# Sliding-mask load behind a later tile, query weights loaded in column parts, key copies in halves, and three joints of the projection in another order

## The chip, the cores and the metric

The kernel runs on 8 cores of one Trainium2 chip. All of them run the same program on their own share of the work, and the time of a run is that of the slowest core, in device microseconds. A core has TensorE for matrix products (PE in the profile), VectorE (DVE), ScalarE (ACT), GpSimd (POOL) and SyncE (SP, which here only issues transfers), each with its own queue of instructions, and 16 DMA engines. Cores 0 to 3 are on one die and 4 to 7 on the other.

## The reference

One decoder layer over 2048 rows of width 1024: a joint input projection, two groups of attention heads, an output projection and a gated feed-forward net, with two normalisations.

```python
def hybrid_layer(x, positions, w_in, b_in, ...):
    (dq, dk, dv, iq, iw, ik, nq, kcm, vcm, ksl, vsl, kwn, vwn, ng) = split_columns(x @ w_in + b_in)
    # rotary on the first quarter of each head of dq, dk, iq, ik, nq, kcm, ksl, kwn
    o_dsa = dsa_mixer(dq, dk, dv, iq, iw, ik)   # index = sum(iw * relu(iq . ik)), softmax over the top 256 keys
    o_nsa = nsa_mixer(nq, ...)                  # compressed keys, 8 chosen blocks of 64, window of 512, summed by gates
    mixed = concatenate([group_rms(o_dsa), group_rms(o_nsa)]) * mix_gain
    h = layer_norm(ALPHA * x + mixed @ w_out, ln1_g, ln1_b)
    return layer_norm(ALPHA * h + (silu(h @ w_gate) * (h @ w_up)) @ w_down, ln2_g, ln2_b)
```

## The kernel before

Each core answers for 256 of the rows as queries (two tiles, T = 0 and 1) and projects the keys and values of all 2048 rows itself. Every fp32 operand is split into a rounded high part (ACT copies it) and the rest (DVE subtracts), and each product is three matmuls: high by high, high by low, low by high. The order of work on each engine is written out by hand, and engines meet at semaphores. There are three phases: projection (here up to about 265 us), attention, and output projection with the feed-forward net. All edits but one lie in the projection.

**Queries.** For k = 0 to 7 (128 rows of the contraction each), SP loads x and the query weights of that k (L307, L308), ACT makes the high parts (L608, L614), DVE the low ones (L807, L811), and PE multiplies (L465): 18 matmuls a k, 2 tiles by 3 column groups (512, 512, 288) by 3. PE waits once a k, for both low parts. Positions and frequencies for the rotary angles are loaded behind k = 0 (L310, L311).

**Keys and values.** PE's `project` (L491) takes x tiles n = 0 to 15 by the key weights (480 columns, 24 matmuls a tile) and then n = 16 to 31 by the value weights (448). A tile n needs `low_x(n)` (DVE, L815, after ACT's `high_x`, L618) and a free one of two banks, which for keys DVE's `take` (L849) empties. POOL rotates the keys; `split_high` and `split_low` (L650 to 652, L854 to 858) split them, PE's `turn_keys` (L538) transposes them, and ACT's `evacuate` (L658 to 660) copies them out. The queries are turned likewise by `fill` (L527) and taken by `take_fill` (L841). PE calls `turn_keys(n - 2)` behind `project(n)`; tiles 16 and 17 are interleaved. Index scores (L475) are put between a tile's k steps; ACT rectifies them (`rectify`, L666) and DVE adds them up (`add_index`, L874 to 880).

**x tiles.** `load_x(n)` waits until tile n - 3 has been projected. Between the loads of tiles 22 to 26 SP issues the sliding-window mask `a_win` and four pieces of 512 KB of the compression net's weights (`c_w_raw`):

```python
load_x(n)
if n == TILES + 6:
    sp.wait_ge(relu_done, len(jobs))
    sp.wait_ge(search_set[1], 1)
    sp.dma_start(win[:, :], ...).then_inc(win_ld, 16)
```

`search_set[1]` is DVE's, behind the additions of all index scores (L887 to 894). The mask's first reader is DVE's `early_maximum(0)` (L906), which stands behind `low_x(24)` and ahead of DVE's evacuation of tile 23; it reads the scores of PE's `early_scan` (L507), two of which stand in each of tiles 23 to 30 (k = 3 and k = 6). They share two banks, so the third scan needs the first maximum done.

**End of the phase.** PE's `hidden` (L565) is the compression net; its last part (1, 0) needs small operands that POOL makes (`pads`, L403 and L405), and ahead of those POOL issues the second copies of key heads 2 and 3 (`augment_keys`, L409 and L410: k_t and a constant half, 512 KB each). The attention's first scores (L1485) need them.

Of the kernel before, what the change touches and what calls it, by code (L numbers as in the profile page):

```python
# [18 lines left out]
F32 = mybir.dt.float32  # L19
# [142 lines left out]
def projection_phase(block, sem, ap, mem, banks, keep, shared):  # L162
# [12 lines left out]
    win_ld, masks_ld, k_1_ld, aug_set, aug_turned, aug_out, inner_done, cmp_done, hid_full, v_done, ones_set = (  # L175
        shared[k] for k in ("win_ld", "masks_ld", "k_1_ld", "aug_set", "aug_turned", "aug_out", "inner_done", "cmp_done", "hid_full", "v_done", "ones_set"))
# [49 lines left out]
    FILL_BANKS = (0, 1, 2, 7, 5, 6)  # L226
    FILLS = 6
# [40 lines left out]
    wq_ld, w_ld = ([sem(f"{name}{k}") for k in range(KT)] for name in ("q_w_ld", "p_w_ld"))  # L268
# [14 lines left out]
    vec, own_pool = sem("p_vec"), sem("p_pool_own")  # L283

# [67 lines left out]
    @block.gpsimd  # L352
    def _(pool):
# [53 lines left out]
        def augment_keys(i):  # L407
            own_rows, aug_rows = (slice(HEAD, P), slice(0, HEAD)) if i < 4 else (slice(0, HEAD), slice(HEAD, P))
            pool.dma_start(k_1[i][own_rows, :], k_t[own_rows, i]).then_inc(k_1_ld[i], 16)  # L409
            pool.dma_start(k_1[i][aug_rows, :], ap["consts"][aug_rows, CCOL["aug"]:CONST_COLS]).then_inc(k_1_ld[i], 16)  # L410
# [35 lines left out]
        augment_keys(2)  # L446
        augment_keys(3)
# [10 lines left out]
    def _(pe):  # L458
        def project_queries(k, T):
            if T == 0:  # L460
                pe.wait_ge(xq_lo_done, k + 1)
                pe.wait_ge(wq_lo_done, k + 1)
            for c, (lo, hi) in enumerate(QB):
                for i, (xs, ws, slot) in enumerate(((xq_hi, wq_hi, k % WQ_RING), (xq_hi, wq_lo, k), (xq_lo, wq_hi, k % WQ_RING))):
                    mm = pe.matmul(banks[Q_BANKS[T][c]][:, 0:hi - lo], xs[:, k, T * P:(T + 1) * P], ws[:, slot, lo:hi],  # L465
                                   start=(k == 0 and i == 0), stop=(k == KT - 1 and i == 2))
# [113 lines left out]
        turn_keys(0)  # L580
        turn_keys(1)
        for n in range(4, TILES):
            project((n,))
# [21 lines left out]
    def _(act):  # L605
# [4 lines left out]
        def high_wq(k):  # L610
            act.wait_ge(wq_ld[k], 32)
# [97 lines left out]
        for n in range(4, TILES):  # L709
# [4 lines left out]
            for r in mine[:2]:  # L714
                rectify(r)
            if n == TILES - 1:
                high_wv(0)
                high_x(n + 2)
                high_wv(1)
            for r in mine[2:]:  # L720
                rectify(r)
        high_wv(2)
        split_high(TILES - 2)
# [44 lines left out]
    def _(dve):  # L768
# [40 lines left out]
        def low_wq(k):  # L809
            dve.wait_ge(wq_hi_done, k + 1)  # L810
# [18 lines left out]
        def query_low(T):  # L829
            dve.wait_ge(q_hi_done, 2 * (T + 1))  # L830
            dve.tensor_tensor(iqs[:, T, :, 2:4], zq[:, T, IQ_AT:IW_AT].rearrange("p (h d) -> p h d", d=IDX_DIM).unsqueeze(2).broadcast_to([P, IDX_HEADS, 2, IDX_DIM]),
                              iqs[:, T, :, 0:2].bitcast(F32), ALU.subtract).then_inc(q_lo_done, 1)

# [131 lines left out]
        dve.wait_ge(bias_k_ld, 32)  # L965
        query_low(0)
        low_x(2)
        take(0)
        take(1)
# [10 lines left out]
        split_low(1)  # L980
        for n in range(FILLS + 1, 2 * FILLS, 2):
            take_fill(n)
        own.settle()
        dve.wait_ge(search_ld, 32)
        take(3)
        for n in range(4, TILES):
# [5 lines left out]
            for r in mine[:2]:  # L992
                add_index(r)
            if n == TILES - 1:
                low_wv(0)
                low_x(n + 2)
                low_wv(1)
            for r in mine[2:]:
                if r == mine[-1] and n == TILES - 1:
                    take(TILES - 1)  # L1000
                add_index(r)
        low_wv(2)
        split_low(TILES - 2)
        for k in range(3, 6):
            low_wv(k)
# [266 lines left out]
EARLY_PIECES = 3  # L1272
EARLY_GROUPS = ((QT - 1, 1), (0, 0), (0, 1))
# [15 lines left out]
def attention_phase(block, sem, ap, mem, banks, keep, shared, block_values, take_block_values, first_mixing, mix, w_ld, gain_ld, mix_done):  # L1289
# [11 lines left out]
    win_ld, masks_ld, k_1_ld, aug_set, aug_turned, aug_out, inner_done, cmp_done, hid_full, v_done, ones_set = (  # L1301
        shared[k] for k in ("win_ld", "masks_ld", "k_1_ld", "aug_set", "aug_turned", "aug_out", "inner_done", "cmp_done", "hid_full", "v_done", "ones_set"))
# [122 lines left out]
    def _(pe):  # L1425
# [36 lines left out]
        def score(s):  # L1462
            n, span, par, q0, q1 = steps[s]
            kind, T, g = quads[n]
            if s == plan.first[n]:
# [7 lines left out]
                if kind != "C":  # L1473
                    pe.wait_ge(k_1_ld[key_head(kind, g)], 32)
# [79 lines left out]
    def _(act):  # L1554
# [29 lines left out]
        for s in range(L):  # L1584
# [22 lines left out]
            if s in w_at:  # L1607
                act.wait_ge(w_ld[w_at[s]], 16)
# [229 lines left out]
def mixing_ffn_phase(block, sem, ap, mem, bank, keep, shared, plan, mix, loaded, done, out):  # L1838
# [173 lines left out]
    def _(act):  # L2012
        def high_w(i):
            act.wait_ge(w_ld[i % LO_RING], 16 * (i // LO_RING + 1))
# [113 lines left out]
def layer(nc, ap, out):  # L2128

    mem = Memory(nc)  # L2130
    with ExitStack() as whole:
# [30 lines left out]
        shared = {k: sem(f"s_{k}") for k in ("win_ld", "masks_ld", "aug_set", "aug_turned", "aug_out", "inner_done", "cmp_done", "hid_full", "v_done", "ones_set", "ident_set", "st_done", "pv_done", "acc_done", "fin_done", "rows_lo")}  # L2162
        shared["k_1_ld"] = [sem(f"s_k_1_ld{i}") for i in range(K_HEADS)]
        mix = mixing_operands(mem)
        f_w_ld, gain_ld, x_ld, rows_ld = [sem(f"f_w_ld{b}") for b in range(LO_RING)], sem("f_gain_ld"), sem("f_x_ld"), sem("f_rows_ld")
# [59 lines left out]
```

## Time and profile before

| what | us |
|---|---|
| three runs | 717.41, 732.06, 717.53 (median 717.53) |
| profiled execution | 720.15 |
| its span on the slowest core, core 5 | 718.3 |
| the other seven cores' spans | 708.7 to 713.6 |
| PE busy on core 5 | 668.9 |

The span runs from a core's first to its last instruction; 1.85 us of the profiled execution lie outside it. The cores do not meet during the program, so only the longest span counts.

### The profile page before, as it was taken

What the parts mean: (1) busy time and instruction counts of PE and PEld (TensorE: products, weight loads), DVE (VectorE), ACT (ScalarE), POOL (GpSimd) and SP (SyncE); (2) the same over time, 40 slices, a digit from 0 to 9 for tenths busy, and PEclk for the clock granted to TensorE, in tenths of its full rate; (3) what the DMA queues carried; (4) which work ended last, traced back from release to release, by engine and by line L of the source; (5) the groups of instructions that cost most, each with busy time, mean ns of one, the idle gap of its engine ahead of it and who ended that gap; (6) DMA issues with size and microseconds to landing.
All of it is one profiled execution on the core that took longest, in us unless ns stands there. A gap on an engine that the chain in (4) does not pass through costs nothing.

```text
span 718.3 us, 9281 instructions; the slowest of 8 cores (708.7 to 718.3 us)
## 1 busy us (share of the span) xinstructions
PE 668.9 (93%) x3202; PEld 513.5 (71%) x3202; DVE 446.4 (62%) x819; ACT 360.4 (50%) x581; POOL 144.6 (20%) x371
## 2 busy tenths in 40 slices
PE   4999999989779998999999999999979999999993
PEld 3888888878669996666455665458768888888882
DVE  3867488895558667688518997155844545464426
ACT  3735577774156345976795333564242434334320
POOL 0057455650023222222223200101000000000001
PEclk9999999999979999999999999999999999999997
DMA  8923122262452239000000084003754445545001
GB/s 251 298 95 116 59 89 76 72 180 90 124 162 93 70 69 222 10 2 2 1 0 2 1 271 172 1 12 164 292 181 171 175 176 175 187 177 200 22 1 59
DMA packets 23423, 81.21 MB, mean 113 GB/s; under 512 B 3280, under 2 KB 11216, under 8 KB 18000
## 3 DMA queue, kind: packets, MB, share of 16 engines
q1 hardware_dynamic: 22576, 75.37, 30.9%
q0 software_dynamic: 800, 5.24, 3.8%
q8 instruction: 26, 0.43, 0.2%
q14 instruction: 21, 0.17, 0.1%
HBM read 76.93 MB, written 1.05 MB: 109 GB/s over the span
## 4 chain that ended last, share of the span: by engine, by line
PE 81%; DVE 7%; DMA 5%; ACT 3%; POOL 2%; issue 2%; POOLq 0%; SPq 0%; DVEq 0%; ACTq 0%
PE bank L491 17%; PE bank L1934 15%; PE bank L1509 11%; PE bank L2005 8%; PE bank L465 4%; PE bank L1450 4%; PE bank L1497 3%; PE bank L1485 3%; PE bank L1953 3%; DMA p_x_raw<-in_x_tiles 2%; PE bank L1496 2%; PE bank L538 1%; PE bank L475 1%; DMA a_k<-in_consts 1%; DVE p_x_lo L815 1%
## 5 line engine op out<-in xcount | busy, mean ns | idle before, releaser
L2063 DVE TENSOR_TENSOR f_w_lo<-f_w_raw,f_w_hi 128x2048 fp32r<-128x2048 f32 x33 | 75.5, 2292 | 84.5 <-ACT f_w_hi L2017 84.4
L2017 ACT ACTIVATE f_w_hi<-f_w_raw 128x2048 fp32r<-128x2048 f32 x33 | 63.0, 1916 | 97.0 <-PE bank L1934 68.6
L491 PE MATMUL bank<-p_w_hi,p_x_hi 128*128 128x480 f32 (+1 forms) x256 | 98.2, 384 | 12.3 <-DVE p_x_lo L815 9.0
L1509 PE MATMUL bank<-a_p,v_all 128*65 128x512 f32 (+3 forms) x272 | 102.5, 460 | 0.0
L1567 ACT ACTIVATE a_p<-bank 128x512 f32<-128x512 f32 (+3 forms) x140 | 64.1, 466 | 69.4 <-PE bank L1497 68.8
L491 PE MATMUL bank<-p_w_hi,p_x_lo 128*128 128x480 f32 (+1 forms) x256 | 96.2, 376 | 0.0
L491 PE MATMUL bank<-p_w_lo,p_x_hi 128*128 128x480 f32 (+1 forms) x256 | 96.1, 375 | 0.0
L1934 PE MATMUL bank<-f_w_hi,f_h_hi 128*128 128x512 f32 x168 | 68.0, 405 | 3.1 <-DVE f_h_lo L2110 3.1
L1485 PE MATMUL bank<-q_hh,k_t 128*128 128x512 f32 (+3 forms) x136 | 67.3, 494 | 3.0 <-DMA a_k<-in_consts 1.9
L1934 PE MATMUL bank<-f_w_lo,f_h_hi 128*128 128x512 f32 x176 | 69.4, 394 | 0.0
L1934 PE MATMUL bank<-f_w_hi,f_h_lo 128*128 128x512 f32 x168 | 67.2, 400 | 0.0
L491 PEld LDWEIGHTS bank<-p_w_hi,p_x_hi 128*128 128x128 f32 x256 | 48.8, 190 | 19.1 <-DVE p_x_lo L815 10.3
L1497 PE MATMUL bank<-a_q,a_k 128*128 128x512 f32 (+3 forms) x136 | 58.6, 431 | 0.0
L815 DVE TENSOR_TENSOR p_x_lo<-p_x_raw,p_x_hi 128x1024 fp32r<-128x1024 f32 x32 | 39.7, 1244 | 25.8 <-ACT p_x_hi L618 25.7
L1450 PE MATMUL bank<-k_t,q_hh 128*128 128x512 f32 x120 | 54.8, 502 | 0.4 <-ACT a_q L1559 0.2
L618 ACT ACTIVATE p_x_hi<-p_x_raw 128x1024 fp32r<-128x1024 f32 x32 | 33.9, 1063 | 40.7 <-DMA p_x_raw<-in_x_tiles 40.7
L491 PEld LDWEIGHTS bank<-p_w_lo,p_x_hi 128*128 128x128 f32 x256 | 48.8, 190 | 6.4
L491 PEld LDWEIGHTS bank<-p_w_hi,p_x_lo 128*128 128x128 f32 x256 | 48.6, 190 | 6.0
L1580 ACT ACTIVATE a_junk_a<-index,tk 128x1024 bf16<-128x1024 f32 (+1 forms) x32 | 50.4, 1576 | 0.0
L1910 POOL TENSOR_TENSOR f_rstd<-f_aggr,f_eps 128x1 f32<-128x1 f32 x4 | 0.8, 190 | 220.0 <-DVE f_aggr L2082 220.0
L157 POOL TENSOR_SCALAR tk<-tk,halves 128x1 f32<-128x1 f32 x48 | 20.2, 422 | 119.9 <-ACT a_junk_a L1580 80.7
L1485 PEld LDWEIGHTS bank<-q_hh,k_t 128*128 128x128 f32 x136 | 26.8, 197 | 21.4 <-issue 11.9
(299 smaller groups left out, 1426.5 us busy)
## 6 DMA issues: line engine op xcount, KB each, us to landing
f_w_raw<-in_w_all SPq DMA_DIRECT2D x37, 1024.0 KB, 5.6
p_x_raw<-in_x_tiles SPq DMA_DIRECT2D x32, 512.0 KB, 3.6
q_w_raw<-in_w_q SPq DMA_DIRECT2D x8, 656.0 KB, 11.3
a_k<-k_t POOLq DMA_DIRECT2D x5, 512.0 KB, 9.7
a_k<-in_consts POOLq DMA_DIRECT2D x5, 512.0 KB, 11.6
p_w_raw<-in_w_k SPq DMA_DIRECT2D x8, 240.0 KB, 16.7
p_w_raw<-in_w_v SPq DMA_DIRECT2D x8, 224.0 KB, 4.7
q_x_raw<-in_xq_t SPq DMA_DIRECT2D x8, 128.0 KB, 8.6
```

The lines of the kernel that those rows point to most:

```text
L491: mm = pe.matmul(z_ps[n % 2][:, 0:cols], x_slot(xs, n)[:, k], ws[:, k, 0:cols], start=(k == 0 and i == 0), stop=(k == KT - 1 and i == 2))
L815: dve.tensor_tensor(x_slot(x_los, n), x_slot(x_raws, n), x_slot(x_his, n).bitcast(F32), ALU.subtract).then_inc(x_lo_done, 1)
L1450: mm = pe.matmul(out[:, :], q_hh[:, T, q], k_t[:, key_head(kind, g), c:c + CHUNK], start=True, stop=not masked)
L1485: pe.matmul(out, keys, q_hh[:, T, q:q + 4, q0:q1], start=True, stop=False)
L1497: pe.matmul(out, keys_1, q_1[n % Q1_RING][:, :, q0:q1], start=False, stop=True).then_inc(st_done, 1)
L1509: pe.matmul(ps_o[n % 2][0:rows, :].rearrange("p (h q) -> p h q", h=4)[:, :, q0:q1], v, p_t[:, s % P_RING, 0:4 * (q1 - q0)].rearrange("p (h ...
L1567: act.activation(p_t[:, s % P_RING, 0:w], ps_st[s % ST_BANKS][:, 0:w], ACT.Exp, scale=SCALE).then_inc(exp_done, 1)
L1580: act.activation(junk_a[T][:, :], index[T][:, :], ACT.Sign, bias=at(T, "thr"), scale=-1.0, accum_out=at(T, "cnt")).then_inc(counted[T], 1)
L1934: mm = pe.matmul(gu_bank(c, T)[:, :], hs[a], pw[w][:, k], start=(half == 0 and k == 0 and n == 0), stop=(half == 1 and k == 3 and n == 2))
L2005: mm = pe.matmul(down_bank(T, half)[:, :], gs[a], pw[w][:, k, half * HALF:(half + 1) * HALF], start=(j == 0 and k == 0 and n == 0), stop=( ...
L2017: act.activation(piece_hi(i), piece_raw(i), ACT.Copy).then_inc(w_hi_done, 1)
L2063: dve.tensor_tensor(piece_lo(i), piece_raw(i), piece_hi(i).bitcast(F32), ALU.subtract).then_inc(w_lo_done, 1)
```

## The change

1. The query weights of k = 0 and 1 are loaded in three column parts each, with a semaphore for each part; `high_wq` and `low_wq` work by part, PE waits by part, and for a high part ahead of the low one. Positions and frequencies are loaded behind k = 1.
2. DVE's order behind the queries: `take(0)`, `low_x(2)` and `take(1)` come ahead of most of `query_low(0)`.
3. `turn_keys(0)` and `turn_keys(1)` move into `project(4)`, behind k = 1 and k = 4; `take(3)` moves ahead of the odd `take_fill`s.
4. Around tile 15, ACT and DVE mix the last index scores, the value weights and `split(14)` in another order.
5. The mask's load, with its wait for `search_set[1]`, moves from behind `load_x(22)` to behind `load_x(26)`. The wait for `relu_done` stays with the net's weights.
6. The copies of key heads 2 and 3 are issued in halves of 1024 columns, near halves first (8 issues for 4), and PE's wait for them moves from a quad's first score matmul to its third.

```diff
         for k in range(KT):
             sp.dma_start(xq_raw[:, k], ap["xq_t"][k * P:(k + 1) * P, :]).then_inc(wq_ld[k], 16)
-            sp.dma_start(wq_raw[:, k], ap["w_q"][k * P:(k + 1) * P, :]).then_inc(wq_ld[k], 16)
-            if k == 0:
+            if k < IN_PARTS:
+                for c, (lo, hi) in enumerate(QB):
+                    sp.dma_start(wq_raw[:, k, lo:hi], ap["w_q"][k * P:(k + 1) * P, lo:hi]).then_inc(wq_part_ld[k][c - 1] if c else wq_ld[k], 16)
+            else:
+                sp.dma_start(wq_raw[:, k], ap["w_q"][k * P:(k + 1) * P, :]).then_inc(wq_ld[k], 16)
+            if k == IN_PARTS - 1:
...
             if n == TILES + 6:
                 sp.wait_ge(relu_done, len(jobs))
+            if n == TILES + 10:
                 sp.wait_ge(search_set[1], 1)
                 sp.dma_start(win[:, :], ap["masks"].bitcast(BF16)[:, 0:WIN_COLS]).then_inc(win_ld, 16)
...
-        augment_keys(2)
-        augment_keys(3)
+        for i in (2, 3):
+            augment_keys(i, 0, SPAN)
+        for i in (2, 3):
+            augment_keys(i, SPAN, SEQ, k_1_far)
...
-            if T == 0:
-                pe.wait_ge(xq_lo_done, k + 1)
-                pe.wait_ge(wq_lo_done, k + 1)
             for c, (lo, hi) in enumerate(QB):
                 for i, (xs, ws, slot) in enumerate(((xq_hi, wq_hi, k % WQ_RING), (xq_hi, wq_lo, k), (xq_lo, wq_hi, k % WQ_RING))):
+                    if T == 0 and (c == 0 or k < IN_PARTS):
+                        if i == 0:
+                            pe.wait_ge(xq_hi_done, k + 1)
+                            pe.wait_ge(wq_hi_done, wq_parts(k, c))
+                        elif i == 1:
+                            pe.wait_ge(wq_lo_done, wq_parts(k, c))
+                        else:
+                            pe.wait_ge(xq_lo_done, k + 1)
...
-        turn_keys(0)
-        turn_keys(1)
         for n in range(4, TILES):
-            project((n,))
+            project((n,), {1: lambda: turn_keys(0), 4: lambda: turn_keys(1)} if n == 4 else {})
             turn_keys(n - 2)
...
+        rectify(mine[0])
+        high_x(TILES + 1)
+        rectify(mine[1])
+        high_wv(0)
+        rectify(mine[2])
+        high_wv(1)
+        split_high(TILES - 2)
+        rectify(mine[3])
         high_wv(2)
-        split_high(TILES - 2)
...
+        index_query_low(0)
+        take(0)
+        low_x(2)
+        take(1)
         query_low(0)
-        low_x(2)
-        take(0)
-        take(1)
+        index_query_low(1)
         query_low(1)
         low_x(3)
...
+        add_index(mine[0])
+        low_x(TILES + 1)
+        low_wv(0)
+        take(TILES - 1)
+        low_wv(1)
+        add_index(mine[1])
         low_wv(2)
         split_low(TILES - 2)
```

On PE, from the last turned queries into tile 4 (`ident` by `k_split` is `turn_keys`), before:

```order
L527 MATMUL bank<-ident,q_iqs 128x128 x3
L538 MATMUL bank<-ident,k_split 128x128 [waits q_out_v,q_out_a,k_split_lo]
L538 MATMUL bank<-ident,k_split 128x128 x5
L538 MATMUL bank<-ident,k_split 128x128 [waits k_split_lo]
L538 MATMUL bank<-ident,k_split 128x128 x5
L491 MATMUL bank<-p_w_hi,p_x_hi 128x480 [waits k_z_done,p_x_lo_done]
```

And now, from the second k step of tile 4 on:

```order
L509 MATMUL bank<-p_w_hi,p_x_lo 128x480
L556 MATMUL bank<-ident,k_split 128x128 [waits q_out_v,q_out_a,k_split_lo]
L556 MATMUL bank<-ident,k_split 128x128 x5
L509 MATMUL bank<-p_w_hi,p_x_hi 128x480
...
L556 MATMUL bank<-ident,k_split 128x128 [waits k_split_lo]
L556 MATMUL bank<-ident,k_split 128x128 x5
L509 MATMUL bank<-p_w_hi,p_x_hi 128x480
...
L556 MATMUL bank<-ident,k_split 128x128 [waits k_evacuated,k_split_lo]
```

The two `turn_keys` stand inside tile 4, three k steps apart, and only three k steps (nine matmuls) lie between `turn_keys(1)` and the `turn_keys(2)` that waits for its evacuation.

On SP, the loads of x tiles 19 to 31 (`p_x_raw`), of the mask and of the net's weights, before:

```order
L297 DMA p_x_raw<-in_x_tiles 128x1024 [waits p_projected] x4
L340 DMA a_win<-in_masks 128x1536 [waits v_search_set1,v_relu_done]
L344 DMA c_w_raw_iq_t<-in_cmp_w 128x8x128
L297 DMA p_x_raw<-in_x_tiles 128x1024 [waits p_projected]
```

And now:

```order
L355 DMA c_w_raw_iq_t<-in_cmp_w 128x8x128 [waits v_relu_done]
L303 DMA p_x_raw<-in_x_tiles 128x1024 [waits p_projected]
L355 DMA c_w_raw_iq_t<-in_cmp_w 128x8x128
L303 DMA p_x_raw<-in_x_tiles 128x1024 [waits p_projected]
L355 DMA c_w_raw_ik_t<-in_cmp_w 128x8x128
L303 DMA p_x_raw<-in_x_tiles 128x1024 [waits p_projected]
L355 DMA c_w_raw_ik_t<-in_cmp_w 128x8x128
L303 DMA p_x_raw<-in_x_tiles 128x1024 [waits p_projected]
L351 DMA a_win<-in_masks 128x1536 [waits v_search_set1]
L303 DMA p_x_raw<-in_x_tiles 128x1024 [waits p_projected] x5
```

The mask stands four x tiles later, and nothing between `load_x(22)` and `load_x(26)` waits for DVE's `search_set[1]` any more.

## Rows read from the trace of the kernel before

**Rows 1.** The page, first part: busy time and share of the span of each engine, core 5.

```profile
PE 668.9 (93%) x3202; PEld 513.5 (71%) x3202; DVE 446.4 (62%) x819; ACT 360.4 (50%) x581; POOL 144.6 (20%) x371
```

**Rows 2.** Spans and mean granted clock of the two longest cores.

```profile
core 2: 713.6 us, clock 0.984
core 5: 718.3 us, clock 0.982
```

**Rows 3.** Waits of PE on core 5: releaser, us in total, times, longest.

```profile
PE bank L465 <- DVE q_w_lo L811: 10.8, 1, 10.8
PE bank L491 <- DVE p_x_lo L815: 9.0, 1, 9.0
...
PE bank L491 <- DVE k_z L849: 3.0, 2, 2.2
...
PE bank L1485 <- DMA a_k<-in_consts: 1.9, 1, 1.9
...
PE bank L538 <- DVE iq_t L841: 0.9, 1, 0.9
```

**Rows 4.** Timeline of the start, core 5: start, duration, instruction, [idle before it <- releaser].

```profile
1.17 0.42 SPq L308 DMA_DIRECT2D q_w_raw<-in_w_q  x1
...
7.45 0.42 ACT L608 ACTIVATE q_x_hi<-q_x_raw 128x256 fp32r<-128x256 f32 x1 [5.42 <-DMA q_w_raw<-in_w_q]
...
9.09 1.52 DVE L811 TENSOR_TENSOR q_w_lo<-q_w_raw,q_w_hi 128x1312 fp32r<-128x1312 f32 x1 [0.76 <-ACT q_w_hi L614]
...
10.76 0.76 PE L465 MATMUL bank<-q_w_hi,q_x_hi 128*128 128x512 f32 x1 [10.76 <-DVE q_w_lo L811]
...
16.76 0.42 ACT L608 ACTIVATE q_x_hi<-q_x_raw 128x256 fp32r<-128x256 f32 x1 [1.38 <-DMA q_w_raw<-in_w_q]
```

**Rows 5.** Stretches of core 5's PE: us, busy (matmuls), granted clock, DMA share, GB/s.

```profile
16.30:42.30 26.00, 26.00 (x132) 1.00 0.90 291
...
202.40:210.40 8.00, 7.87 (x27) 0.67 0.38 112
210.40:215.70 5.30, 5.30 (x28) 1.00 0.33 102
```

**Rows 6.** Timeline behind the queries, core 5: the take of key tile 0.

```profile
55.32 1.21 DVE L849 TENSOR_TENSOR k_z<-bank,k_bias 128x480 f32<-128x480 f32 x2
```

**Rows 7.** Timeline, core 5: `turn_keys(2)` and the last step of the split that follows it.

```profile
76.82 0.82 PE L538 MATMUL bank<-ident,k_split 128*128 128x128 f32 x6
...
81.39 0.21 DVE L858 TENSOR_TENSOR k_split<-k_z,k_split 128x64 fp32r<-128x64 f32 x1
```

**Rows 8.** Timeline around the last key tile, core 5, PE and DVE.

```profile
154.34 0.74 DVE L877 SCALAR_TENSOR_TENSOR index<-v_relu,iw,index 128x512 f32<-128x512 f32 x1
...
154.57 0.45 PE L491 MATMUL bank<-p_w_hi,p_x_hi 128*128 128x448 f32 x1 [2.24 <-DVE k_z L849]
```

**Rows 9.** Timeline around the mask's load, core 5: SP, ACT and PE.

```profile
172.87 6.15 SPq L297 DMA_DIRECT2D p_x_raw<-in_x_tiles  x2
188.02 0.33 SPq L340 DMA_DIRECT2D a_win<-in_masks  x1
...
200.16 1.06 ACT L618 ACTIVATE p_x_hi<-p_x_raw 128x1024 fp32r<-128x1024 f32 x1 [16.24 <-DMA p_x_raw<-in_x_tiles]
...
202.53 0.74 PE L491 MATMUL bank<-p_w_hi,p_x_hi 128*128 128x448 f32 x1 [8.96 <-DVE p_x_lo L815]
```

**Rows 10.** The mask's first readers, with min/median/max ns, and its landing, core 5.

```profile
L906 DVE CUSTOM_DVE_ANT_0 v_junk_e<-bank,a_win x8: 680/690/693, 207.8 to 236.6; 128x512 bf16<-128x512 f32 x8
...
DMA to landing us min/median/max: 4.7/4.7/4.7
```

**Rows 11.** Timeline at the end of the projection, core 5: POOL's issues, PE's last part.

```profile
264.53 0.57 POOL L410 DMA_DIRECT2D a_k<-in_consts  x1
...
265.41 0.21 POOL L403 CAST c_pairs_hi<-c_pos 128x16 fp32r<-128x16 f32 x1 [0.30 <-PE bank L565]
...
266.08 0.36 PE L565 MATMUL bank<-c_pairs_hi,c_w_hi 128*128 128x256 f32 x1
```

More of the change, by code:

```diff
@@ L174, in projection_phase @@
         keep[k] for k in ("kc", "kc_1", "vc", "index", "tk", "peaks", "halves", "halve", "nmax", "win", "q_1", "k_1", "causal_b", "cmp_b", "picks"))
-    win_ld, masks_ld, k_1_ld, aug_set, aug_turned, aug_out, inner_done, cmp_done, hid_full, v_done, ones_set = (
-        shared[k] for k in ("win_ld", "masks_ld", "k_1_ld", "aug_set", "aug_turned", "aug_out", "inner_done", "cmp_done", "hid_full", "v_done", "ones_set"))
+    win_ld, masks_ld, k_1_ld, k_1_far, aug_set, aug_turned, aug_out, inner_done, cmp_done, hid_full, v_done, ones_set = (
+        shared[k] for k in ("win_ld", "masks_ld", "k_1_ld", "k_1_far", "aug_set", "aug_turned", "aug_out", "inner_done", "cmp_done", "hid_full", "v_done", "ones_set"))
     rest, key_pairs = PLACE["rest"], pairs[0]
@@ L226, in projection_phase @@
     FILL_BANKS = (0, 1, 2, 7, 5, 6)
+    IN_PARTS = 2
     FILLS = 6
@@ L267, in projection_phase @@
     small_ld, bias_q_ld, bias_k_ld, search_ld, bias_v_ld, net_ld = (sem(f"{k}_ld") for k in ("p_small", "q_bias", "k_bias", "v_search", "v_bias", "c_net"))
-    wq_ld, w_ld = ([sem(f"{name}{k}") for k in range(KT)] for name in ("q_w_ld", "p_w_ld"))
+    wq_ld, w_ld = [sem(f"q_w_ld{k}") for k in range(KT)], shared["w_ld"]
+    wq_part_ld = [[sem(f"q_w_part{k}{c}") for c in (1, 2)] for k in range(IN_PARTS)]
     x_ld, w1_ld = [sem(f"p_x_ld{b}") for b in range(X_RING)], [sem(f"c_w1_ld{b}") for b in range(2)]
@@ L283, in projection_phase, with wq_parts @@
     vec, own_pool = sem("p_vec"), sem("p_pool_own")
+    def wq_parts(k, c):
+        return 3 * k + c + 1 if k < IN_PARTS else 3 * IN_PARTS + k - IN_PARTS + 1
     def t_banks(t):
@@ L405, in pads, with augment_keys @@
             pool.tensor_tensor(lo, src, hi.bitcast(F32), ALU.subtract).then_inc(pads_set, 1)
[L407 removed]
+        def augment_keys(i, lo=0, hi=SEQ, done=k_1_ld):
             own_rows, aug_rows = (slice(HEAD, P), slice(0, HEAD)) if i < 4 else (slice(0, HEAD), slice(HEAD, P))
[L409 to L410 removed]
+            pool.dma_start(k_1[i][own_rows, lo:hi], k_t[own_rows, i, lo:hi]).then_inc(done[i], 16)
+            pool.dma_start(k_1[i][aug_rows, lo:hi], ap["consts"][aug_rows, CCOL["aug"] + lo:CCOL["aug"] + hi]).then_inc(done[i], 16)
         pool.wait_ge(trig_done, 6)
@@ L610, in high_wq @@
         def high_wq(k):
+            if k < IN_PARTS:
+                for c, (lo, hi) in enumerate(QB):
+                    if c:
+                        act.wait_ge(wq_part_ld[k][c - 1], 16)
+                    act.activation(wq_hi[:, k, lo:hi], wq_raw[:, k, lo:hi], ACT.Copy).then_inc(wq_hi_done, 1)
+                return
             act.wait_ge(wq_ld[k], 32)
@@ L713, in _ @@
             mine = jobs_at.get(n, range(0))
[L714 to L721, printed above, removed]
+            if n < TILES - 1:
+                for r in mine:
+                    rectify(r)
+        rectify(mine[0])
[6 more added lines that the diff above has]
+        rectify(mine[3])
         high_wv(2)
-        split_high(TILES - 2)
         high_wv(3)
@@ L809, in low_wq @@
         def low_wq(k):
-            dve.wait_ge(wq_hi_done, k + 1)
+            if k < IN_PARTS:
+                for c, (lo, hi) in enumerate(QB):
+                    dve.wait_ge(wq_hi_done, wq_parts(k, c))
+                    dve.tensor_tensor(wq_lo[:, k, lo:hi], wq_raw[:, k, lo:hi], wq_hi[:, k, lo:hi].bitcast(F32), ALU.subtract).then_inc(wq_lo_done, 1)
+                return
+            dve.wait_ge(wq_hi_done, wq_parts(k, 0))
             dve.tensor_tensor(wq_lo[:, k], wq_raw[:, k], wq_hi[:, k % WQ_RING].bitcast(F32), ALU.subtract).then_inc(wq_lo_done, 1)
@@ L832, in query_low @@
                               iqs[:, T, :, 0:2].bitcast(F32), ALU.subtract).then_inc(q_lo_done, 1)
+        def query_low(T):
             half = HEADS // 2
@@ L980, in _ @@
         split_low(1)
+        take(3)
         for n in range(FILLS + 1, 2 * FILLS, 2):
@@ L984, in _ @@
         dve.wait_ge(search_ld, 32)
-        take(3)
         for n in range(4, TILES):
@@ L991, in _ @@
             mine = jobs_at.get(n, range(0))
[L992 to L1001, printed above, removed]
+            if n < TILES - 1:
+                for r in mine:
+                    add_index(r)
+        add_index(mine[0])
[4 more added lines that the diff above has]
+        add_index(mine[1])
         low_wv(2)
         split_low(TILES - 2)
-        for k in range(3, 6):
-            low_wv(k)
+        low_wv(3)
+        add_index(mine[2])
+        low_wv(4)
+        add_index(mine[3])
+        low_wv(5)
         split_low(TILES - 1)
@@ L1272 @@
 EARLY_PIECES = 3
+W_LOADED = 32
 EARLY_GROUPS = ((QT - 1, 1), (0, 0), (0, 1))
@@ L1300, in attention_phase @@
                           "nmax", "win", "q_1", "k_1", "causal_b", "cmp_b", "picks"))
-    win_ld, masks_ld, k_1_ld, aug_set, aug_turned, aug_out, inner_done, cmp_done, hid_full, v_done, ones_set = (
-        shared[k] for k in ("win_ld", "masks_ld", "k_1_ld", "aug_set", "aug_turned", "aug_out", "inner_done", "cmp_done", "hid_full", "v_done", "ones_set"))
+    win_ld, masks_ld, k_1_ld, k_1_far, aug_set, aug_turned, aug_out, inner_done, cmp_done, hid_full, v_done, ones_set = (
+        shared[k] for k in ("win_ld", "masks_ld", "k_1_ld", "k_1_far", "aug_set", "aug_turned", "aug_out", "inner_done", "cmp_done", "hid_full", "v_done", "ones_set"))
     plan = Schedule()
@@ L1496, in score @@
                 pe.matmul(out[:, :, 0:b - a], mask, ident_b[:, a:b].unsqueeze(1).broadcast_to([P, 4, b - a]), start=False, stop=False, skip_group_check=True)
+            if s == plan.first[n] and kind != "C":
+                pe.wait_ge(k_1_ld[key_head(kind, g)], 32)
+                if kind == "W" and T:
+                    pe.wait_ge(k_1_far[key_head(kind, g)], 32)
             pe.matmul(out, keys_1, q_1[n % Q1_RING][:, :, q0:q1], start=False, stop=True).then_inc(st_done, 1)
@@ L1607, in _ @@
             if s in w_at:
-                act.wait_ge(w_ld[w_at[s]], 16)
+                act.wait_ge(w_ld[w_at[s]], W_LOADED + 16)
                 act.activation(mix["early_hi"][w_at[s]][:, :], mix["w_raw"][:, w_at[s]], ACT.Copy).then_inc(w_hi_done, 1)
@@ L2013, in high_w @@
         def high_w(i):
-            act.wait_ge(w_ld[i % LO_RING], 16 * (i // LO_RING + 1))
+            act.wait_ge(w_ld[i % LO_RING], W_LOADED + 16 * (i // LO_RING + 1))
             if i > EARLY_PIECES:
@@ L2162, in layer @@
         shared = {k: sem(f"s_{k}") for k in ("win_ld", "masks_ld", "aug_set", "aug_turned", "aug_out", "inner_done", "cmp_done", "hid_full", "v_done", "ones_set", "ident_set", "st_done", "pv_done", "acc_done", "fin_done", "rows_lo")}
+        shared["k_1_far"] = {i: sem(f"s_k_1_far{i}") for i in (2, 3)}
         shared["k_1_ld"] = [sem(f"s_k_1_ld{i}") for i in range(K_HEADS)]
         mix = mixing_operands(mem)
-        f_w_ld, gain_ld, x_ld, rows_ld = [sem(f"f_w_ld{b}") for b in range(LO_RING)], sem("f_gain_ld"), sem("f_x_ld"), sem("f_rows_ld")
+        f_w_ld = shared["w_ld"] = [sem(f"w_ld{b}") for b in range(LO_RING)]
+        gain_ld, x_ld, rows_ld = sem("f_gain_ld"), sem("f_x_ld"), sem("f_rows_ld")
         mix_done = [sem(f"f_{k}") for k in ("squared", "rinv_done", "scaled", "w_hi_done", "w_lo_done")]
```

4 lines of the change are left out of this document (1 added, 3 removed).

## The prediction

> **What bounds the kernel now.** I read the page first. TensorE is busy 93% of the span [rows 1], so time can only come out of its idle stretches and of stretches at half clock. Next the spans: core 5 is 4.7 us longer than the next core [rows 2], so the trace of core 5 sets the time of this execution. Last its PE waits [rows 3]: the longest are the start (10.8 us) and the x tile behind the mask's load (9.0 us); those on `k_z` (3.0), on the key copies (1.9) and on `iq_t` (0.9) are small. The change edits the place of each of these five, so I cost it place by place on core 5. Between the places PE runs without idle time, so what is gained at one stays gained unless a later place waits for another engine or a load; I say so where that is.
>
> **Start: weights in parts.** Now SP issues the 656 KB of k = 0 at 1.17 and ACT begins at 7.45, when all of it has landed; ACT splits x (0.42) and the whole block, and DVE subtracts until 10.61; PE starts at 10.76 [rows 4]. With parts, the first 512 of 1312 columns land earlier: at 1.17 + 0.39 x 6.3 = 3.6 if the bytes arrive evenly and in order, at 7.45 if all parts arrive together. I take 5.2, a little ahead of the middle, since the parts are issued in order. Then come 0.42 for x and 0.5 for the part (the whole block took from 7.87 to about 9.05), and PE, which now asks for the high part alone, starts at about 6.2: 4.6 us sooner. Not all of it is kept, as the later loads arrive no sooner: the fourth pair lands at 16.76 [rows 4], and four more issues on SP, 0.42 each, push k = 2 and 3 back a little. At full clock PE needs 26.0 / 132 x 18 = 3.5 us a k [rows 5], so starting at 6.2, with the first k and a half at about half pace, it asks for k = 2 at about 15.5 and k = 3 at about 19. DVE gives the low weights of k = 2 now with the angles ahead of them; I count 0.7 us of idle at k = 2 and 0.2 at k = 3. Kept: **-3.6** (bounds 0, if the loads set the pace, and -4.5). Nothing else hides in it: the four ACT and four DVE instructions more stand where both wait for loads.
>
> What the trace shows of many loads at once is a rate: from 16.3 to 42.3 the DMA engines are 90% busy at 291 GB/s [rows 5], with pieces of 128 to 656 KB in flight together. Against splitting speaks a rule of the Trainium skill, "DMA: Bandwidth & Descriptors", section Bandwidth: batch transfers to 1 MiB or more, since each (section Anatomy of one DMA, there for GpSimd's path) has about 2.0 us of fixed cost. If those 2.0 us came one behind another, four parts more would cost an estimated 8 us and the start would lose 4 us; the row speaks against that, as pieces overlap.
>
> **Behind the queries.** PE waits 0.8 us for `take(0)`, which begins at 55.32 behind three subtractions and `low_x(2)` [rows 3, 6]. In the new order it stands behind one subtraction and ends before the fills do, so the wait goes: **-0.8**.
>
> **The turns inside tile 4.** The 0.9 us wait for `iq_t` goes [rows 3], since tile 4's first k steps cover it. But a new one comes. From the start of a `turn_keys` through ACT's evacuation, `high_x`, `low_x` and the split to the last low part is a chain of 81.39 + 0.21 - 76.82 = 4.8 us [rows 7]. It used to start ahead of tile 4, with all of its 24 matmuls as cover (5.2 us); now it starts at its k = 4, with nine matmuls (2.0) and the second turn itself (0.6) as cover. So `turn_keys(2)` waits 2.2 us where it waited for nothing: 2.2 - 0.9 = **+1.3** (bounds -0.9, if ACT reaches the split ahead of the evacuation, and +2.6, if the restart runs at half clock for some matmuls).
>
> **The last key tile.** PE waits 2.24 us for `take(15)`, behind additions of 0.74 us each on DVE [rows 8]. The new order takes it two additions sooner and splits tile 14 sooner by as much; ACT's part of that split still waits for the rectified scores ahead of it. Two additions: **-1.4** (bounds 0 and -2.2).
>
> **The mask.** SP issued two x loads until 179.0, then nothing until the mask at 188.02 [rows 9]: `search_set[1]` held it, and the load of tile 23 behind it. With six transfers then in flight that tile landed at 200.16, and PE stood until 202.53, 8.96 us [rows 9]; then it ran at granted clock 0.67 of the stretch: 27 matmuls in 8.0 us where the next stretch has 28 in 5.3 [rows 5]. Without the wait, `load_x(23)` goes when tile 20 is projected, at about 183.7 (193.6 less two tiles of 24 matmuls at about 0.2 us), one piece of the net's weights and one x tile every 5 us, so tile 23 is there in time and runs from 193.4 to 198.8. `load_x(26)` then goes at 198.8, the mask at 199.2, and it lands 4.7 us later as before [rows 10] or a little sooner: 203.7. DVE reaches `early_maximum(0)` at about 196.7 and stands there until 204.4 (0.69 for the operation, rows 10). Queued behind it are the second maximum, the evacuation of tile 23, a count and `low_x(25)`. PE meets this twice: its third early scan, at about 201.3, needs the first maximum, 3.1 us; and some matmuls behind such a wait run at half clock; `low_x(25)`, at about 208.5, is then just covered. Tile 25 starts at about 209.4 for 215.6 now: **-6.2** (bounds: -11, the whole 8.96 and the 2.0 of slow clock, if nothing waits; -2, if the mask takes as long as tile 23's load did, 12 us, which would hold the scan until 212). DVE's own work of some 5.0 us a tile leaves it 0.3 a tile to catch up; until then PE follows it.
>
> **Key copies.** POOL's four issues end at 265.10, its small operands follow the PE at 265.41, and PE's last part starts at 266.08 [rows 11]. An issue is 0.57 long, 0.51 apart. Eight end at about 267.1, so the operands end at 267.7 and PE's last part starts 1.65 later; behind it PE waited 1.9 for the copies [rows 3], and the near halves, and the wait at the third matmul, take that off. Then the net's scores and not the copies end last: **+0.6** (bounds -1.0, if a half's issue is half as long, and +1.5).
>
> **Sum.** -3.6 - 0.8 + 1.3 - 1.4 - 6.2 + 0.6 = -10.1, and I give back 0.7 for half clock behind the two new waits: -9.4, so 720.15 becomes 710.7. The median of the runs is 2.6 lower than this execution; its slowest core, like core 2 here, would have waited about 1 us less behind the mask, so I take 8.4 from 717.53: **709**.
>
> **Rivals.** First, *the mask is hidden*: DVE gets it early enough that no scan waits, and the gain there is the whole 11 instead of 6.2: 709 - 4.8 = 704. For it: on other cores loads may be faster; against it: the mask can't be issued before tile 23 is projected, and its reader stands one tile later. Second, *the loads set the pace of the start*: PE starts early and then waits at each k, so it ends the queries where it did: 709 + 3.6 = 712.5. For it: the fourth pair lands 6 us after PE's present start, and DMA is 90% busy; against: PE then needs 3.5 us a k, more than the loads' 3. Third, *the parts land together*, at 7.45: PE starts at 7.45 + 0.42 + 0.5 = 8.4, 2.2 later than forecast: 711.2. For it: they share the engines; against it: they are issued in order. Fourth, on the other side, *the mask lands late*: its load joins `load_x(26)`, the last weights and the other cores' traffic. The sum is even when the scan waits 8.4 us longer, that is, when the mask lands at 212, 12.9 us after its issue, against 4.7 now and 12 for the slowest of the former burst; beyond it, 719 and more. That the change does nothing there is excluded: the order shows the wait gone from its place.
>
> **How the numbers follow.** 0.60 for the forecast (706 to 711.5), 0.13 for the first rival, 0.14 for the second and 0.08 for the third, 0.03 for the fourth, 0.02 for something else. The range takes the first three in, with the cores' differences: 702.5 to 714.5. Two per cent is 14.35 us, about what a measurement here tells from no change: faster than 703.2 needs the hidden mask and a full start (0.07), slower than 731.9 is beyond every case but a gross mishap (0.01); the rest, 0.92, is within 2%.
>
> **What would show it.** PE's first matmul near 6.2 and the queries' end near 38.5 (42.3 now); no wait on `k_z` near 56 and below 1 us near 154; a wait of about 2 us at the second `turn_keys` behind tile 4; `load_x(23)` issued near 183.7 less the earlier gains, no long wait on `p_x_lo`, and instead a wait of about 3 us of L507 on DVE's first maximum; PE's last `hidden` part held by POOL for about 1.6 us. I am wrong if PE waits for the loads at k = 1 to 3 for more than 2 us, or if the mask lands more than 7 us after its issue.

## The result, and the profile after

The changed kernel took 732.25 us (median of four runs, 724.61 to 741.76) against 717.47 for the kernel before; the ratio is 1.0103, with an interval of [1.0076, 1.0131]: slower by 1%, where 709 was forecast. In every one of these four runs some cores show a lower mean granted clock (0.91 to 0.96) than the others (0.98 to 0.99), and the ratio is from the two that lost least by it. The profiled execution took 726.21.

The spans of its cores fall into two groups, four cores each:

```profile
core 0: 704.4 us, clock 0.990
core 1: 707.3 us, clock 0.989
core 2: 724.4 us, clock 0.946
core 3: 722.2 us, clock 0.947
core 4: 721.8 us, clock 0.949
core 5: 720.5 us, clock 0.950
core 6: 706.8 us, clock 0.985
core 7: 707.0 us, clock 0.989
```

Cores 0, 1, 6 and 7 are 2 to 6 us faster than the same cores before (709.3, 712.1, 708.7 and 712.5), and near the 708.9 that the forecast's -9.4 gives for core 5; cores 2 to 5 are 13 to 20 us above them. Stretches of core 5 (columns as in [rows 5]) show where that comes from:

```profile
150.00:158.00 8.00, 6.29 (x35) 1.00 0.51 152
158.00:162.00 4.00, 4.00 (x21) 0.81 0.00 0
162.00:200.00 38.00, 37.74 (x163) 0.81 0.51 155
212.00:316.00 104.00, 101.94 (x524) 0.81 0.34 75
316.00:324.00 8.00, 7.99 (x40) 0.98 0.00 1
```

On core 1, whose clock stayed up, the longest of these stretches reads:

```profile
212.00:316.00 104.00, 100.45 (x587) 1.00 0.35 75
```

From 150 to 158 the granted clock is 1.00; then it is 0.81, neither of the two levels 1.2 and 2.4 GHz, until about 317 (and lower for a while behind the early scan: 0.72 from 200 to 212), with PE busy for 154 of these 159 us; then 1.00 again. In the same 104 us PE gets 524 matmuls done instead of 587, 11% fewer. The step shows within one tile, too: the 448-column matmuls of `project` start 0.20 us apart up to 157.75 and 0.23 apart from 157.97 on. About 16 us lie between the means of the two groups of cores, and they are lost by the end of these 159 us: the last matmul that reads `a_win` starts at 336.19 on core 5 and at 322.99 on core 1, and from there both need the same 384.3 us to their end.

The places of the change themselves, PE's waits on core 5 (compare [rows 3]):

```profile
PE bank L483 <- ACT q_w_hi L631: 6.7, 1, 6.7
PE bank L556 <- DVE k_split L889: 3.7, 2, 2.0
...
PE bank L525 <- DVE a_nmax L937: 2.8, 1, 2.8
...
PE bank L1519 <- ACT a_p L1605: 2.0, 4, 0.9
...
PE bank L583 <- POOL c_pairs_lo L416: 1.1, 1, 1.1
PE bank L483 <- DVE q_w_lo L840: 0.8, 1, 0.8
```

The waits on `p_x_lo` (9.0), `k_z` (3.0), `iq_t` (0.9) and the key copies (1.9) are gone, and the ones that the forecast named stand in their place: the second `turn_keys` behind tile 4, the early scan, the last part of `hidden`. Their times on core 5 (as in [rows 4, 7, 8]):

```profile
6.66 0.76 PE L483 MATMUL bank<-q_w_hi,q_x_hi 128*128 128x512 f32 x1 [6.66 <-ACT q_w_hi L631]
...
38.59 0.38 PE L509 MATMUL bank<-p_w_hi,p_x_hi 128*128 128x480 f32 x1
...
73.37 0.88 PE L556 MATMUL bank<-ident,k_split 128*128 128x128 f32 x6 [2.00 <-DVE k_split L889]
...
152.80 0.88 PE L556 MATMUL bank<-ident,k_split 128*128 128x128 f32 x6 [1.71 <-DVE k_split L889]
```

The last row is `turn_keys(14)`, for which PE has waited 1.7 us, some 5 us before the clock falls. Around the mask, on core 1, whose clock stayed up (compare [rows 9, 10]):

```profile
196.21 0.33 SPq L303 DMA_DIRECT2D p_x_raw<-in_x_tiles  x1
196.58 0.43 SPq L351 DMA_DIRECT2D a_win<-in_masks  x1
```

```profile
201.34 0.69 DVE L937 CUSTOM_DVE_ANT_0 v_junk_e<-bank,a_win 128x512 bf16<-128x512 f32 x1 [7.44 <-DMA a_win<-in_masks]
```

```profile
202.10 0.50 PE L525 MATMUL bank<-k_t,q_hh 128*128 128x512 f32 x1 [3.50 <-DVE a_nmax L937]
```

The mask is issued behind `load_x(26)` and lands 4.6 us later; DVE has waited 7.4 us for it, and PE's third early scan 3.5 for DVE.

### The profile page after: what moved, and what is told of

Its sections match the earlier page's. It is cut to its first block, busy times and chain, and to the rows that moved or that the text cites. A ratio compares the mean times of both kernels' runs of the same rounds, so it can differ in the third digit from the quotient of the medians.

```text
span 724.4 us, 9291 instructions; the slowest of 8 cores (704.4 to 724.4 us)
## 1 busy us (share of the span) xinstructions
PE 685.6 (95%) x3202; PEld 530.4 (73%) x3202; DVE 447.0 (62%) x823; ACT 362.2 (50%) x585; POOL 149.5 (21%) x375
## 4 chain that ended last, share of the span: by engine, by line
PE 86%; DVE 5%; ACT 2%; DMA 2%; issue 2%; POOL 2%; SPq 1%; POOLq 0%; DVEq 0%; ACTq 0%
PE bank L509 22%; PE bank L1972 15%; PE bank L1547 11%; PE bank L2043 8%; PE bank L1486 4%; PE bank L1535 3%; PE bank L1519 3%; PE bank L1991 3%; PE bank L483 3%; PE bank L1530 2%; PE bank L556 1%; PE bank L493 1%; PE bank L583 1%; DMA q_w_raw<-in_w_q 1%; DVE f_w_lo L2101 1%
## 5 line engine op out<-in xcount | busy, mean ns | idle before, releaser
L1547 PE MATMUL bank<-a_p,v_all 128*65 128x512 f32 (+3 forms) x272 | 104.7, 469 | 0.0
L509 PE MATMUL bank<-p_w_hi,p_x_hi 128*128 128x480 f32 (+1 forms) x256 | 102.6, 401 | 0.6 <-DVE p_w_lo L852 0.3
L509 PE MATMUL bank<-p_w_hi,p_x_lo 128*128 128x480 f32 (+1 forms) x256 | 100.6, 393 | 0.0
L509 PE MATMUL bank<-p_w_lo,p_x_hi 128*128 128x480 f32 (+1 forms) x256 | 100.4, 392 | 0.0
L1486 PE MATMUL bank<-k_t,q_hh 128*128 128x512 f32 x120 | 56.7, 519 | 0.7 <-DVE a_nmax L1689 0.3
L509 PEld LDWEIGHTS bank<-p_w_lo,p_x_hi 128*128 128x128 f32 x256 | 52.4, 205 | 6.1
L509 PEld LDWEIGHTS bank<-p_w_hi,p_x_hi 128*128 128x128 f32 x256 | 52.4, 205 | 6.0 <-issue 1.2
L509 PEld LDWEIGHTS bank<-p_w_hi,p_x_lo 128*128 128x128 f32 x256 | 52.4, 205 | 5.6
L1547 PEld LDWEIGHTS bank<-a_p,v_all 128*65 128x65 f32 x272 | 36.2, 141 | 8.7
```

The source lines that it names most:

```text
L509: mm = pe.matmul(z_ps[n % 2][:, 0:cols], x_slot(xs, n)[:, k], ws[:, k, 0:cols], start=(k == 0 and i == 0), stop=(k == KT - 1 and i == 2))
L1486: mm = pe.matmul(out[:, :], q_hh[:, T, q], k_t[:, key_head(kind, g), c:c + CHUNK], start=True, stop=not masked)
L1547: pe.matmul(ps_o[n % 2][0:rows, :].rearrange("p (h q) -> p h q", h=4)[:, :, q0:q1], v, p_t[:, s % P_RING, 0:4 * (q1 - q0)].rearrange("p (h ...
```

## Experiments

There are three theories on the drop of the clock. **Less idle**: the idle stretches that the change removes had kept the clock up. **One joint**: something around tile 15 sets it off, as it begins 5 us behind. **Chance**: it has nothing to do with the kernel. The experiments ran on three chips, and ratios are to the kernel before on the same chip in the same session (medians there 719.01, 717.61 and 717.98); a comparison of two ratios can be one across chips. "Cores dropped" counts runs in which some core's mean granted clock was under 0.97.

**The changed kernel again.** No edit.

> The changed kernel once more, as a control. Three theories on its granted clock of 0.81 from about 158 to 318 us on some pairs of cores. 'Less idle': PE's long idle stretches (9 us at the mask, 2 us at the last key tile) had kept the clock up, and the change takes them out; then most runs again show one or more pairs of cores at a mean granted clock near 0.95 or 0.91, the slowest core at 720 to 740 us, and the other cores at 704 to 709. 'One joint': the same here; it differs in the next kernels. 'Chance': the drop has nothing to do with the kernel; then it shows as seldom as in the kernel before, about one run in four, and the median is near 708.

Median 710.65, ratio 0.9878 [0.9859, 0.9898]; cores dropped in one run of 5, and in none of 11 of the kernel before. So the change is worth 8.4 us where no clock drops, and the first four runs, which all had the drop, were not typical. The profiled execution (708.33):

```profile
core 1: 706.5 us, clock 0.989
core 2: 706.3 us, clock 0.989
core 3: 704.9 us, clock 0.989
core 4: 706.2 us, clock 0.988
core 5: 705.8 us, clock 0.989
```

All eight cores lie between 704 and 707. Before, 10 us lay between the shortest span and the longest, and up to 6 of them were the wait for tile 23: in that execution it was 9.0 us on core 5 [rows 3], but these on cores 2 and 3:

```profile
PE bank L491 <- DVE p_x_lo L815: 7.7, 1, 7.7
```

```profile
PE bank L491 <- DVE p_x_lo L815: 3.1, 1, 3.1
```

**The mask back at tile 22**, in the changed kernel.

```diff
-            if n == TILES + 10:
                 sp.wait_ge(search_set[1], 1)
```

> The changed kernel with the mask's load and its wait back behind load_x(22). 'Less idle', with the mask's 9 us as the idle stretch that counts: the clock stays up in most runs, and the slowest core takes 714 to 716 us (the changed kernel's 708 plus the 6 us that the mask costs). 'One joint' (what comes before 158 us sets the drop off, since the drop begins there, 35 us ahead of the mask's place): the drop shows as often as in the changed kernel, 725 us or more. 'Chance': one run in four.

Median 713.86, ratio 0.9929 [0.9913, 0.9944]; cores dropped in one run of 6. Against 0.9878 beside it, the mask's move is worth 0.5%, 3.7 us. In the profiled execution PE waits 6.3 us on `p_x_lo` on the slowest core, and 4.4 to 6.8 on the eight.

**The mask at tile 26 alone**, in the kernel before.

```diff
+            if n == TILES + 10:
                 sp.wait_ge(search_set[1], 1)
```

> The kernel before with the mask's load moved alone. My forecast's term for it is -6.2 us on the slowest core, so about 711 us where no clock drops. 'Less idle': the drop shows in most runs, some cores at a mean granted clock of 0.95 or less, 720 to 735 us. 'One joint': no drop, about 711. 'Chance': one run in four.

Median 714.74, ratio 0.9940 [0.9924, 0.9957]: 4.3 us. Cores dropped in one run of 6. Both runs put the term near 4, not 6.2: the 9.0 us wait was that of one core in one execution, in which the other seven waited 3.1 to 7.7.

**The old order around tile 15**, in the changed kernel: ACT and DVE as before the change (ACT's part shown).

```diff
-        rectify(mine[0])
-        high_x(TILES + 1)
-        rectify(mine[1])
-        high_wv(0)
...
+            if n == TILES - 1:
+                high_wv(0)
+                high_x(n + 2)
+                high_wv(1)
+            for r in mine[2:]:
+                rectify(r)
+        high_wv(2)
         split_high(TILES - 2)
-        rectify(mine[3])
-        high_wv(2)
```

> The changed kernel with the old order of ScalarE and VectorE around the last key tile (tile 15). My forecast's term for it is 1.4 us, so about 709.5 us on cores whose clock stays up. 'One joint', with this joint as the one (the drop to 0.81 begins some 4 us behind it): the clock stays up in most runs, 709 to 711 us. 'Less idle' with the mask's stretch: the drop shows as often as in the changed kernel, 722 to 740. 'Chance': one run in four.

Median 712.54, ratio 0.9900 [0.9875, 0.9925]; cores dropped in two runs of 6. The joint's order does not keep the drop away. Its worth, 1.6 us, has the forecast's size (1.4), but the intervals overlap.

**The query weights whole**, in the changed kernel.

```diff
-    IN_PARTS = 2
+    IN_PARTS = 0
```

> The changed kernel with the query weights of k = 0 and 1 loaded whole again, positions and frequencies behind k = 0; PE's finer waits (high part first) stay. 'The start's term is 3.6 us as forecast': PE's first matmul near 9.2 instead of 6.2 and the queries' end near 41.5 instead of 38.6, 713 to 714 us for the changed kernel's 710.7. Rival 'the loads set the pace': the queries end at 39 to 40 with whole loads too, 711. On the clock: 'less idle' (fewer idle stretches of PE make the drops to 0.81 likelier) sees drops in about as many runs as in the changed kernel, 'chance' in as many as in the kernel before.

Median 713.84, ratio 0.9946 [0.9933, 0.9959]; cores dropped in one run of 6. On core 5 PE starts at 8.78 and the keys at 40.30, for 6.66 and 38.59 with parts:

```profile
8.78 0.77 PE L483 MATMUL bank<-q_w_hi,q_x_hi 128*128 128x512 f32 x1 [8.78 <-ACT q_w_hi L636]
...
40.30 0.38 PE L509 MATMUL bank<-p_w_hi,p_x_hi 128*128 128x480 f32 x1
```

So the finer waits alone bring 2.0 of the 4.1 us by which PE's first matmul moved. They bring next to nothing to the end of the queries: with whole loads PE does one matmul and waits again, 0.7 us for `q_w_lo`, and the second starts at 10.25. The keys start at 41.05 before, 40.89 here and 38.41 in the changed kernel, on the mean of the eight cores of each profiled execution. So the 2.6 us by which they moved come from the parts, and that the loads set the pace whatever their parts is refuted.

**Both turns together** behind k = 1 of tile 4.

```diff
-            project((n,), {1: lambda: turn_keys(0), 4: lambda: turn_keys(1)} if n == 4 else {})
+            project((n,), {1: lambda: (turn_keys(0), turn_keys(1))} if n == 4 else {})
```

> The changed kernel with both early turns of keys together behind k = 1 of tile 4. 'The evacuation's chain of 4.8 us is what turn_keys(2) waits for': the chain starts two thirds of the way sooner, the 2.0 us wait of turn_keys(2) on k_split is 0.3 or less, and the time falls by 1.5 to 2.0 us, to about 709. Rival 'the wait is set by the load of x tile 5 or by POOL's rotation of tile 2': the wait stays near 2 us, 710.7.

Ratio 0.9861 [0.9842, 0.9880] from the two runs of 4 in which no core dropped (707.01 and 708.22). That is 1.2 to 1.9 us below the changed kernel's two ratios, with overlapping intervals. The wait fell from 2.0 to 0.23 us, so it was the evacuation's chain (core 5):

```profile
71.70 0.87 PE L556 MATMUL bank<-ident,k_split 128*128 128x128 f32 x6 [0.23 <-DVE k_split L889]
```

**The mask at tile 24.**

```diff
-            if n == TILES + 10:
+            if n == TILES + 8:
```

> The changed kernel with the mask's load behind load_x(24) instead of load_x(26). 'The mask's landing is what the third early scan waits for': issued near 188.6, after search_set[1] is set, it lands before VectorE asks for it at about 193, the wait of 2.8 to 4.0 us on a_nmax goes, and the time falls by 3 to 4 us, to about 707; no x tile comes late, since every 5 us carry one x tile and one piece. Rival 'the mask delays the load of tile 24 or 25': a wait on p_x_lo of 1 to 4 us takes its place, 709 to 711.

Median 704.33, ratio 0.9816 [0.9801, 0.9830]; cores dropped in one run of 6. PE waits neither for `a_nmax` nor for an x tile. The issue stands behind `load_x(24)` and needs no wait there:

```profile
182.59 0.33 SPq L303 DMA_DIRECT2D p_x_raw<-in_x_tiles  x1
182.97 0.42 SPq L351 DMA_DIRECT2D a_win<-in_masks  x1
```

```profile
DMA to landing us min/median/max: 5.0/5.0/5.0
```

On core 5 it lands at 188, before its reader comes at 190.4. Expected were 3 to 4 us of gain and 707; it is 4.5 to 5.1 by the ratios, across chips. The wait for the mask had cost more than its own length, as PE ran on at half clock behind it. These are core 5's ten us behind the third early scan in the control, and the same ten us of core 5 here:

```profile
200.00:210.00 10.00, 10.00 (x39) 0.74 0.16 54
```

```profile
200.00:210.00 10.00, 10.00 (x50) 1.00 0.26 85
```

From 180 to 212 the granted clock is 1.00 on all eight cores here, and 0.89 to 0.95 on seven of eight in the control.

**Three mends**: the last two, and the far halves of the copies issued behind the small operands.

```diff
-        for i in (2, 3):
-            augment_keys(i, SPAN, SEQ, k_1_far)
         pool.wait_ge(hid_full, 3)
         pads(1, 0)
+        for i in (2, 3):
+            augment_keys(i, SPAN, SEQ, k_1_far)
```

> The changed kernel with three edits at once: both early turns of keys together (as in the run before last), the mask behind load_x(24) (as in the last), and the far halves of the key copies issued behind the small operands of the net's last part, so that TensorE's last part no longer waits 1.6 us for GpSimd. 'The three waits are separate': 2.0 + 3.3 + 1.0 to 1.6 less, about 704 us. Rival 'POOL's issues are hidden anyway, or the copies come late': only 5 us less, 705 to 706, with a wait on a_k or on exp in place of the last. On the clock: this has the least idle time of all, so 'less idle' sees more drops to 0.81 here than anywhere; 'chance' as many as elsewhere.

Median 699.64, ratio 0.9750 [0.9736, 0.9764]: 2.5% below the kernel before and 1.3% below the changed one. It expected 704; the waits on POOL (1.6) and on the scan are gone, 0.2 us is left at the second turn, and the wait that remains at the first scores is `exp`'s, 1.2 us. With the waits the half clock behind them went: the granted clock from 45 to 80 and from 180 to 212 is 1.00 on every core, which the sum of three waits had left out. Cores dropped in none of 4 runs.

**The changed kernel a third time.**

> The changed kernel a third time, for the question what made its first runs slower than the kernel before: the granted clock of 0.81 on two pairs of cores. 'The change brings the drop on' (in whatever way): again half or more of the runs show some cores at a mean granted clock below 0.97, against a sixth of the runs of the kernel before. 'Chance': about one run in five, as in all kernels so far, and the others at 709 to 711 us, some 8 us below the kernel before.

Median 709.63, ratio 0.9887 [0.9861, 0.9913]; cores dropped in 2 runs of 6, and in 3 of 11 of the kernel before.

**The copies whole**, in the changed kernel.

```diff
-        for i in (2, 3):
-            augment_keys(i, 0, SPAN)
-        for i in (2, 3):
-            augment_keys(i, SPAN, SEQ, k_1_far)
+        augment_keys(2)
+        augment_keys(3)
```

> The changed kernel with the copies of key heads 2 and 3 issued whole again (four issues instead of eight); PE's wait for them stays at the third score matmul. 'GpSimd's four issues more hold TensorE's last part': the wait of 1.6 us on the small operands goes, a wait for the copies of up to 1.9 us comes at the first scores, and the time is within 1 us of the changed kernel, 710 to 711. Rival 'the halves are worth their issues': the wait for the copies is longer than 1.6 us, 711 to 713. Rival 'the halves cost': no wait for the copies takes its place, 708 to 709.

Median 711.71, ratio 0.9915 [0.9889, 0.9941]; cores dropped in one run of 6. The wait on POOL goes, and a wait of 0.5 to 2.5 us on the copies comes. Behind it four cores kept their clock and four lost it for 3 us or more, core 6 among them:

```profile
PE bank L1531 <- DMA a_k<-in_consts: 1.8, 1, 1.8
```

```profile
261.00:264.00 3.00, 1.09 (x5) 1.00 1.13 218
264.00:267.00 3.00, 3.00 (x11) 0.56 1.22 246
267.00:270.00 3.00, 3.00 (x16) 0.87 1.17 227
```

The halves seem to gain 2 us instead of costing 0.6, though the two intervals overlap.

**Three mends again.**

> The three mends once more. On the clock: 'less idle makes the drops likelier' wants more drops here than in the changed kernel and the kernel before; 'chance' about one run in five, and the others at 699 to 701 us. The time of the undisturbed runs was 2.5% under the kernel before and should be so again.

Median 700.51, ratio 0.9761 [0.9735, 0.9787]; cores dropped in 3 runs of 8. One of these is the profiled execution, and it shows the drop in another part of the program, the feed-forward net, on cores 6 and 7 alone:

```profile
core 5: 698.4 us, clock 0.991
core 6: 716.4 us, clock 0.950
core 7: 715.6 us, clock 0.951
```

```profile
520.00:674.00 154.00, 154.00 (x604) 0.81 0.42 147
680.00:698.00 18.00, 18.00 (x80) 1.00 0.00 1
```

It is the same level, for 159 us again (516.6 to 675.5 on core 6), and costs 18 us, with no joint, mask or removed idle stretch near it; it begins while PE waits 2.3 us for DVE, as PE does on core 5, whose clock stayed up. **One joint** as the only cause is refuted by this trace and by the old joint's two drops. **Less idle** expected most drops with the three mends: 3 of 12 runs, against 3 of 11 for the changed kernel in its two later sessions and 6 of 33 for the kernel before; the eleven experiments together have 15 of 63. That is no clear difference, and **chance** is not refuted; counts this small could hide a moderate one. But chance is not shown either. The changed kernel's later sessions and the kernel before have 9 of 44 together; if each run were a draw of its own, four drops in four runs, as in the changed kernel's first session, would come about once in 570 sessions, by an estimate from these counts. And on the first of the three chips the kernel before had none in 11 runs, and the four kernels beside it 5 in 23. Why the first four runs all had it, and what starts it, is open.

## Why the prediction was wrong

**The step that failed** is the sentence that what is gained at a place stays gained, with the sum that rests on it: it took the granted clock of the execution before, 1.00 but for short falls behind waits, to hold for the changed one. On cores 2 to 5 of the profiled execution it was 0.81 for 159 us, which cost about 16 us and more than took back the gain of 9. The other three runs have no trace; the slowest core of each had a mean granted clock of 0.91 to 0.95. None of the four rivals had it: the one on the slower side was the mask, and the clock stood only as 0.7 us given back. The longest of the three runs of before, 732.06, 14.5 above the others, was a sign that something of that size happens without any change (its cause is not on record), and the range left it out.

The Trainium skill, "TensorE: Matmul & The Clock Gate", section Seeing it yourself, tells of a limit on peak current that takes a whole die to 13/16 of the clock, 1.95 GHz, and holds it while the load lasts. The level agrees, 0.81. The scope and the course agree in some runs only. In the two traces with a drop, pairs of cores fell (2 and 3 of one die with 4 and 5 of the other; later 6 and 7), for about 159 us of a load that lasted 700. In five runs without a trace, of 785.87 to 797.01 us, all four cores of one die had a mean of 0.80 to 0.83 over the whole program, which is what the page tells. And most runs had no drop on any core, with all eight at work. What was measured decides.

**The local steps** held where the clock did. On core 5, `turn_keys(14)` came 4.4 us earlier (157.24 to 152.80); the four terms up to there add up to -4.5. One by one: PE's start at 6.66 (forecast 6.2), the keys' start 3.5 us earlier (3.6); the wait on `take(0)` gone; 2.0 us at the second turn (2.2); 1.7 at `turn_keys(14)` for 2.24 + 0.59, a gain of 1.1 (1.4); 2.7 to 4.1 us at the early scan, by core (3.1); 1.6 for POOL where the clock was up (1.65). The whole, by the medians of the two later sessions, is -8.4 us twice (719.01 to 710.65, 717.98 to 709.63), the figure taken for the median. That it is met so closely is luck in part, since terms of it were wrong in opposite directions.

**Three terms had the wrong size.** The mask's -6.2 measured 3.7 and 4.3: I took it from the core with the longest wait, and the other cores of that execution had waited less. The half clock behind the two new waits, 0.7 in the sum, cost more: from the second turn to the next one it is 5.9 us on core 5 and 7.5 on core 0, which ran at half clock; that hit four cores of the first profiled execution and one of the control. From the third early scan to the fifth it is 5.4 us at full clock (mask at tile 24), and 1.6 to 2.8 more on seven cores of the control. The rows of before had shown as much: 27 matmuls in 8.0 us, where 28 take 5.3 [rows 5], is a loss of some 2.8 us, and not the 2.0 of the forecast. The key copies' +0.6 measured about -2.0, with overlapping intervals, so it is not shown that it differs from nothing; what the forecast left out is the half clock behind the wait for whole copies, which four of eight cores had. The start, -3.6, measured 3.5 on core 5 and 2.6 on the mean of the cores. Taking the parts out cost more (0.9946 against 0.9878 and 0.9887, some 4.5 us), but across chips, and seven of eight cores of that profiled execution ran at half clock behind the second turn, so its worth in the whole time is not shown.

## What to carry to other kernels

When the runs of the kernel before differ by more than the effect that is forecast, look for what the long one had, and price that as a case of its own before the local gains. Read each run's granted clock by core before comparing times, and repeat a comparison in which one kernel's cores differ by 15 us from one another. A wait that moves with a load should be placed by two dates, when what it waits for is set and when its reader comes: the mask at tile 24 lies between them, with no wait of PE for it; at 26 it cost some 5 us more and at 22 some 8, the half clock behind the waits included (by ratios, across chips).

## What the runs showed that was not expected

The granted clock has a level of 0.81 beside the two; it fell and rose on pairs of cores, for 159 us in both traces that have it (five other runs show whole dies near it for the whole program), and cost 11% of the matmuls of a stretch (524 for 587 in 104 us), less than the 19% that the level says. And waits of one length do and don't cost the clock: behind the same 2.0 us at the second turn of the profiled execution after, core 0 ran the next 3 us at 0.50 and core 5 at 1.00:

```profile
73.30:76.30 3.00, 3.00 (x11) 0.50 0.06 23
```

```profile
73.30:76.30 3.00, 2.93 (x17) 1.00 0.31 117
```
